# Four token-tiled boundary products, from two accumulators by chunk to one 512-column accumulator by token tile

**Profiler page.** The page is one execution under the profiler, slowest core; times in us unless marked ns, Lnnn a source line. Parts: engine busy times, 40 slices in busy tenths (PEclk is TensorE's granted clock), DMA queues, the critical chain, the costliest instruction groups (busy, mean ns, idle before and its releaser), DMA issues.

```text
span 1193.8 us, 18434 instructions
## 1 busy us (share of the span) xinstructions
PE 1176.6 (99%) x7048; PEld 1026.1 (86%) x7048; DVE 765.5 (64%) x1079; ACT 598.3 (50%) x875; POOL 144.7 (12%) x174
## 2 busy tenths in 40 slices
PE   7999999999999999999999999999999999999998
PEld 6999988888888887898878888888899978888886
DVE  6667545486877545564445677764668887777652
ACT  6765564444544344543434544444577656544441
POOL 1000000050122001211100112110101101111100
PEclk9999999999999999999999999999999999999999
DMA  8655345543555654645435455456436225555440
GB/s 323 237 195 194 108 141 179 195 153 142 211 181 208 228 191 153 229 155 189 163 131 214 152 190 199 176 198 225 149 142 212 72 91 206 206 198 180 176 176 35
DMA packets 32421, 212.03 MB, mean 178 GB/s; under 512 B 4233, under 2 KB 4893, under 8 KB 8168
## 3 DMA queue, kind: packets, MB, share of 16 engines
q1 hardware_dynamic: 29384, 201.68, 46.9%
q0 software_dynamic: 2688, 9.26, 2.1%
q10 hardware_dynamic: 288, 0.23, 0.1%
HBM read 210.08 MB, written 1.08 MB: 177 GB/s over the span
## 4 chain that ended last, share of the span: by engine, by line
PE 95%; DVE 2%; ACT 1%; issue 1%; POOL 1%; DMA 0%; DVEq 0%; POOLq 0%; ACTq 0%
PE acc L457 44%; PE acc L627 17%; PE aux L457 10%; PE acc L629 9%; PE acc L528 1%; PE acc L581 1%; PE acc L578 1%; PE acc L530 1%; PE acc L583 1%; PE acc L532 1%; PE acc L486 1%; PE aux L2730 1%; PE aux L2791 1%; PE aux L719 1%; PE aux L2335 1%
## 5 line engine op out<-in xcount | busy, mean ns | idle before, releaser
L430 ACT ACTIVATE wh<-raw 128x2048 fp32r<-128x2048 f32 x189 | 360.6, 1913 | 169.9 <-PE acc L457 127.0
L438 DVE TENSOR_TENSOR wl<-raw,wh 128x2048 fp32r<-128x2048 f32 x126 | 288.0, 2293 | 235.2 <-ACT wh L430 228.3
L627 PE MATMUL acc<-hx,wh 128*128 128x512 f32 x864 | 305.4, 399 | 0.0
L629 PE MATMUL acc<-hx,wl 128*128 128x256 f32 x864 | 242.7, 281 | 0.0
L627 PEld LDWEIGHTS acc<-hx,wh 128*128 128x128 f32 x864 | 162.4, 188 | 40.2
L457 PE MATMUL acc<-wh,hx 128*128 128x512 f32 x576 | 184.2, 395 | 0.0
L629 PEld LDWEIGHTS acc<-hx,wl 128*128 128x128 f32 x864 | 163.2, 189 | 0.0
L445 DVE TENSOR_TENSOR wl<-raw,wh 128x1024 fp32r<-128x1024 f32 x127 | 159.5, 1256 | 1.4 <-ACT wh L430 1.0
L457 PE MATMUL acc<-hx,wh 128*128 128x256 f32 x704 | 128.9, 285 | 0.0
L457 PEld LDWEIGHTS acc<-wh,hx 128*128 128x128 f32 x576 | 108.1, 188 | 23.5 <-issue 1.1
L457 PE MATMUL acc<-wl,hx 128*128 128x512 f32 x288 | 112.2, 389 | 0.0
(11 more groups left out here) (388 smaller groups left out, 1927.7 us busy)
## 6 DMA issues: line engine op xcount, KB each, us to landing
raw<-in_stream SPq DMA_DIRECT2D x189, 1024.0 KB, 4.8
bias_b<-in_bias POOLq DMA_DIRECT2D x6, 512.0 KB, 5.7
grow<-in_grows POOLq DMA_DIRECT2D x4, 512.0 KB, 4.3
nbias<-strip POOLq DMA_DIRECT2D x4, 512.0 KB, 4.5
x<-in_x SPq DMA_DIRECT2D x2, 512.0 KB, 4.0
raw<-in_stream SPq DMA_DIRECT2D x2, 512.0 KB, 6.3
y<-x SPq DMA_DIRECT2D x4, 256.0 KB, 2.0
s<-cums POOLq DMA_DIRECT2D x1, 512.0 KB, 4.0
```

Of the source, the lines that this page charges most:

```text
L430: nc.scalar.activation(wh[:, s, :], raw[:, s, :], ACT.Copy).then_inc(hi_ready, 1)
L438: nc.vector.tensor_tensor(wl[:, s, :], raw[:, s, :], wh[:, s, :].bitcast(F32), ALU.subtract).then_inc(lo_ready, 1)
L627: nc.tensor.matmul(out[:, :], wh[:, s, cols], hx[:, k].rearrange("p a n -> p (a n)"), start=(k == 0), stop=False, skip_group_check=True)
L629: last = nc.tensor.matmul(out[:, 0:SEQ], wl[:, s, cols], hh[:, k, :], start=False, stop=(k == KT - 1), skip_group_check=True)
```

**Timings so far.**

| | before |
|---|---|
| median of 3 runs | 1195.64 us (1195.27 to 1195.86) |
| the profiled execution | 1195.6 us, span 1193.8 us |
| PE busy | 1176.6 us (99%), 7048 matmuls |
| DVE busy | 765.5 us (64%) |
| ACT busy | 598.3 us (50%) |
| chain that ended last | PE 95%, DVE 2%, ACT 1%, issue 1%, POOL 1% |
| PE waiting for another engine, longest | 7.5 us, once, at the start |
| TensorE clock granted | 9 tenths or more in every slice |

**Task.**

```python
# part one
h = rms_norm(x, mlp_norm_g)
x = x + relu(h @ w_up) ** 2 @ w_down              # w_up 1024 x 4096
# part two, two layers; before the second layer the keys and values are made
kv = rms_norm_2(h, kv_norm) @ kv_w                # six slices of 256 columns: kc vc ks vs kw vw
...
normed = rms_norm_2(h, ffn_norm_pre[layer])
a, b = split(normed @ ffn_w_in[layer])            # 2 x 2816 columns
h = h + rms_norm_2((silu(a) * b) @ ffn_w_out[layer], ffn_norm_post[layer])
```

**Change tried.** In all four places the first two chunks are laid out as one matrix of 512 columns, half its depth in each chunk, and `early_w` multiplies them: one accumulator bank for each token tile, filled over both chunks. The readers follow: a copy, Silu or product that took one chunk's two token tiles takes one token tile of both chunks. The transposes of the second token tile are issued before the last low product of the first (`MID = 7`).

```diff
+MID = 7
...
-        def early_w(pe, c, g, n, t, mid=None):
+        def early_w(pe, c, g, ah, al, n, t, mid=None):
...
             for k in range(KT):
                 s, cols = (c + k // WKT).mod(SLOTS), slice(k % WKT * WW, (k % WKT + 1) * WW)
                 pe.wait_ge(tile_hi, 16 * n + KT * t + k + 1)
-                mm(out[:, :], hh[:, k, tok], wh[:, s, cols], start=(k == 0))
-                mm(out[:, :], hh[:, k, tok], wl[:, s, cols])
+                mm(out[:, :], ah[:, k, tok], wh[:, s, cols], start=(k == 0))
+                mm(out[:, :], ah[:, k, tok], wl[:, s, cols])
...
-        def early_n(pe, c, g, ah, al, n, t, mid=None):
...
-            for i, lo in (((0, 0), (0, 1), (1, 0), (1, 1)) if t else ((0, 0), (1, 0), (0, 1), (1, 1))):
-                part(i, lo)
+        def late_bank(engine, name, t):
+
+            if t:
+                engine.wait_ge(mm_done, START[name] + LATE)
+            else:
+                engine.wait_ge(wide_done, WIDE[name] + 1)
+            return acc[(GROUP[name] + t) % 2]
...
-            def up_copy(i):
-
-                act.wait_ge(mm_done, START["up"] + i + 1)
-                g = GROUP["up"] + i
-                a.activation(up_n[:, i].rearrange("p t n -> p (t n)"), acc[g % 2][:], ACT.Copy).then_inc(acc_out[g % 2], 1)
+            def up_copy(t):
+
+                bank = late_bank(act, "up", t)
+                a.activation(up_n[:, :, t, :], bank[:].rearrange("p (i n) -> p i n", i=LATE), ACT.Copy
+                             ).then_inc(acc_out[(GROUP["up"] + t) % 2], 1)
...
-                early_n(pe, i0, g0, hh, hl, m, 0, ((1, 1, 4), lambda: tile_pe(pe, m, m, 1)))
-                early_n(pe, i0, g0, hh, hl, m, 1)
+                early_w(pe, i0, g0, hh, hl, m, 0, (MID, lambda: tile_pe(pe, m, m, 1)))
+                early_w(pe, i0, g0, hh, hl, m, 1)
...
+    def late(m):
+
+        return [k_tiles(m, 0, k0, WKT, WW) for k0 in (0, WKT)]
+
+    ch += late(a["w_up"][0][:, CW * UP_LOOP:]) + [k_tiles(a["w_up"][0], CW * i) for i in range(UP_LOOP)]
```

More of the change, by code:

```diff
@@ L68 @@
     _g += GROUP_COUNT[_name]
-WIDE_COUNT = {"gates": 8, "out": 2, "down": 2, "ret": 8, "ret_out": 2, "ffn_out_0": 3, "nsa_out": 2, "ffn_out_1": 3}
+WIDE_COUNT = {"gates": 8, "out": 2, "up": 1, "down": 2, "ret": 8, "ret_out": 2, "ffn_in_0": 1, "ffn_out_0": 3,
+              "nsa": 1, "nsa_out": 2, "ffn_in_1": 1, "ffn_out_1": 3}
 WIDE = {}
@@ L554, in early_w @@
                 pe.wait_ge(tile_lo, 16 * n + KT * t + k + 1)
-                last = mm(out[:, :], hl[:, k, tok], wh[:, s, cols], stop=(k == KT - 1))
+                last = mm(out[:, :], al[:, k, tok], wh[:, s, cols], stop=(k == KT - 1))
                 if t and k == WKT - 1:
@@ L1295, in silu, with silu_n @@
                     a.activation(fsil[:, s % 2, :], fpre[:, s % 2, 0, :], ACT.Silu).then_inc(sil_out, 1)
[L1297 to L1301, removed]
+                def silu_n(t):
+                    bank = late_bank(act, name, t)
+                    a.activation(fsil_n[:, :, t, :], bank[:, 0:CW].rearrange("p (i n) -> p i n", i=LATE), ACT.Silu
+                                 ).then_inc(late_sil, 1)
                 silu_n(0)
@@ L1344, in _, with kn_take @@
                              scale=gains[:, 4, k:k + 1]).then_inc(norm_hi, 1)
[L1346 to L1350, removed]
+            def kn_take(t):
+                bank = late_bank(act, "nsa", t)
+                a.activation(kn[:, :, t, :], bank[:].rearrange("p (i n) -> p i n", i=2), ACT.Copy
+                             ).then_inc(acc_out[(GROUP["nsa"] + t) % 2], 1)
             def stage_hi(*chunks):
@@ L1794, in out_xn, with up_square @@
                 v.tensor_scalar(xn[:, t, :], x[:, t, :], stat[:, t, 7:8], None, ALU.mult).then_inc(xn_out, 1)
-            def up_square(i):
-                group_out(dve, GROUP["up"] + i)
-                r = up_n[:, i].rearrange("p t n -> p (t n)")
+            def up_square(t):
+                group_out(dve, GROUP["up"] + t)
+                r = up_n[:, :, t, :]
                 v.scalar_tensor_tensor(r, r, 0.0, r, ALU.max, ALU.mult).then_inc(up_sq, 1)
@@ L1989, in one, with late @@
                     v.tensor_tensor(ft[:, s % 2, :], fsil[:, s % 2, :], fpre[:, s % 2, 1], ALU.mult).then_inc(ft_ready, 1)
[L1991 to L1996, removed]
+                def late(t):
+                    dve.wait_ge(late_sil, TT * layer + t + 1)
+                    bank = late_bank(dve, name, t)
+                    v.tensor_tensor(ft_n[:, :, t, :], fsil_n[:, :, t, :], bank[:, CW:WW].rearrange("p (i n) -> p i n", i=LATE),
+                                    ALU.mult).then_inc(acc_out[(GROUP[name] + t) % 2], 1)
                 late(0)
@@ L2493, in _ @@
             tile_pe(pe, 0, 0, 0)
-            early_n(pe, c, g, hh, hl, 0, 0, ((1, 1, 0), lambda: tile_pe(pe, 0, 0, 1)))
-            early_n(pe, c, g, hh, hl, 0, 1)
+            early_w(pe, c, g, hh, hl, 0, 0, (MID, lambda: tile_pe(pe, 0, 0, 1)))
+            early_w(pe, c, g, hh, hl, 0, 1)
             c, g = c + LATE, g + LATE
@@ L2503, in up_turn @@
             def up_turn():
+                pe.wait_ge(up_sq, TT)
                 for i in range(LATE):
-                    pe.wait_ge(up_sq, i + 1)
                     for sub in range(2):
@@ L2561, in _ @@
             c0, g0 = START["ret"], GROUP["ret"]
-            early_w(pe, c0, g0, 1, 0, (4, lambda: tile_pe(pe, 1, 1, 1)))
-            early_w(pe, c0, g0, 1, 1)
+            early_w(pe, c0, g0, hh, hl, 1, 0, (4, lambda: tile_pe(pe, 1, 1, 1)))
+            early_w(pe, c0, g0, hh, hl, 1, 1)
             product_t(pe, c0 + 2, g0 + 2, hh, hl)
@@ L2622, in late_turn @@
             def late_turn(layer):
+                for t in range(TT):
+                    group_out(pe, GROUP[f"ffn_in_{layer}"] + t)
                 for i in range(LATE):
-                    group_out(pe, GROUP[f"ffn_in_{layer}"] + i)
                     for t in range(TT):
@@ L2632, in _ @@
             tile_pe(pe, 3, 3, 0)
-            early_n(pe, c, g, kvh, kvl, 3, 0, ((1, 1, 4), lambda: tile_pe(pe, 3, 3, 1)))
-            early_n(pe, c, g, kvh, kvl, 3, 1)
+            early_w(pe, c, g, kvh, kvl, 3, 0, (MID, lambda: tile_pe(pe, 3, 3, 1)))
+            early_w(pe, c, g, kvh, kvl, 3, 1)
             def turn_keys():
+                for t in range(TT):
+                    group_out(pe, GROUP["nsa"] + t)
                 for i in range(2):
-                    nsa_out_of(pe, ("ks", "kw")[i])
                     for s in range(2):
@@ L2959, in lay_out @@
     ch += wide(a["w_out"][0])
-    ch += [k_tiles(a["w_up"][0], CW * i) for i in list(range(UP_LOOP, UP_LOOP + LATE)) + list(range(UP_LOOP))]
+    def late(m):
+        return [k_tiles(m, 0, k0, WKT, WW) for k0 in (0, WKT)]
+    ch += late(a["w_up"][0][:, CW * UP_LOOP:]) + [k_tiles(a["w_up"][0], CW * i) for i in range(UP_LOOP)]
     ch += wide(a["w_down"][0])
@@ L2974, in ffn @@
         win, wout = a["ffn_w_in_2"][layer], a["ffn_w_out_2"][layer]
-        res = [k_tiles(np.concatenate([win[:, P * j:P * (j + 1)], win[:, FFN + P * j:FFN + P * (j + 1)]], axis=1), 0)
-               for j in list(range(FFN_LOOP, FFN_KT)) + list(range(FFN_LOOP))]
+        res = late(np.concatenate([win[:, P * FFN_LOOP:FFN], win[:, FFN + P * FFN_LOOP:]], axis=1))
+        res += [k_tiles(np.concatenate([win[:, P * j:P * (j + 1)], win[:, FFN + P * j:FFN + P * (j + 1)]], axis=1), 0)
+                for j in range(FFN_LOOP)]
         res += [k_tiles(wout, 0, WKT * i, WKT, WW) for i in range(5)]
@@ L2992, in lay_out @@
     q_w = of_heads(nsa[:, 0:D], 1)
-    for name in NSA_CHUNKS:
+    ch += late(np.concatenate([kv[:, CW * kv_at[n]:CW * (kv_at[n] + 1)] for n in ("ks", "kw")], axis=1))
+    for name in NSA_CHUNKS[2:]:
         if name in kv_at:
```

**After the run.** Run time stayed within half a per cent, down by 0.21%.

The changed kernel takes 1193.14 us (median of 14 runs, 1192.71 to 1193.95) against 1195.64 us before (14 runs), 2.5 us less; the ratio is 0.9979, 95% interval 0.9972 to 0.9987. The profiled execution took 1192.8 us, with a span of 1191.0 us, against 1193.8.

What follows compares the result with a forecast made beforehand. TensorE was taken to bound the kernel at the changed places: 11.71 - 10.88 = 0.83 us saved a boundary, 3.3 us over four, a little perhaps lost in sparse attention, giving 1192.6 us, range 1191.7 to 1194.3.

Steps and rivals of the forecast that it cites:

- TensorE sets the end there: At the four changed boundaries: TensorE bounds the kernel, so the saving of 0.83 us each, 3.3 us over four, is all on it.
- a little in sparse attention: In sparse attention, where other engines sometimes lead, a little of the 3.3 us saved may be lost again.
- the single product behind the second tile's transposes: At each boundary: one product of 0.23 us stands between those transposes and the first use of the second tile's high part.
- The strongest way to a slower kernel: Single product fails to cover second tile's hand-over: TensorE waits 1.3 us a boundary, 5.2 in all, 1197.5 us; slower 0.06.
- the loss at the start of the stretch: First gated projection: about 0.2 us lost early, first high parts coming at ScalarE's pace, 0.27 us each against 0.24.
- The range: Whole kernel: forecast time between 1191.7 and 1194.3 us, around 1192.6 us.
- The likeliest case: Whole kernel: faster by over 0.2%, chance 0.76.
- slots and banks: At the boundaries: first bank free earlier, second no later; first chunk's slot freed some 2 us later, two chunks before its successor.

**Why the prediction was right, and which term was off.**

**Main cause: the width of the products. Two of 256 columns cost more than one of 512.** Of the gain of 2.5 us, 2.2 us are the width. With the layout, the banks, the readers and the place of the transposes kept, and only each 512-column product issued as two of 256, the kernel took 1195.35 us, against 1195.64 before the change and 1193.14 with it. Products of 256 columns follow each other every 0.120 us, products of 512 every 0.227 us. In place of 96 narrow ones there are 48 wide ones, at four boundaries: 192 times 0.0133 us is 2.56 us. In the kernel with each wide product cut in two, the first 46 narrow products lost 0.11 us a boundary over count times interval, where the 23 wide ones lose 0.18; that takes 0.3 us back, and leaves 2.2. The other 0.3 us, 0.07 a boundary, are the new order and layout: they stand in the trace (a stretch of 12.51 us in place of 12.58) but are too small for the kernel's time to show. The difference of 0.0133 us also came out where it was measured alone, with the 384 wide products of the down projection cut in two: 4.8 us more, where 384 times 0.0133 us is 5.1. In the Trainium skill, the page "TensorE: Matmul & The Clock Gate", section "Back-to-back issue gap", gives 262 cycles for 256 columns and 518 for 512 at the full clock, for matmuls without their weight load; two of the first less one of the second would be 6 cycles, an estimate of 2.5 ns. These traces have 13.3 ns for this kernel's float32 products with a weight load each, so by that page's gap the change would have brought 0.5 us, an estimate, and the measurement decides.

**Right: TensorE sets the end there, so the saving reaches it.** The forecast was that the time saved on TensorE would all arrive, but for a little in sparse attention. The changed kernel gains 0.6 us in each of the four stretches, keeps it through the stages between them, retention and sparse attention included, and waits for the other engines as before: apart from the start, its three longest groups of waits are 1.1, 1.0 and 1.0 us in both traces.

**Right: the single product behind the second tile's transposes is enough.** The strongest way to a slower kernel was that TensorE would wait there some 1.3 us a boundary. It doesn't wait: the 25 products issued behind those transposes take 5.68 us, 0.227 each. Even with no product there at all the wait is 0.18 us a boundary and the kernel took 1193.80 us, so that way was over-priced about seven times; no measured time stood behind its 1.3 us.

**Off in size: the loss at the start of the stretch was counted as won back.** The forecast was 0.83 us a boundary and 3.3 in all, cut to 3.0 on the suspicion that sparse attention would lose some. It took all of 11.71 us before and set 48 times 0.227, 10.88 us, against it, as if the 0.19 us by which the old stretch exceeded 96 times 0.120 would go with the change; the reason given was that the high parts came at ScalarE's pace, 0.27 us each against 0.24 us of products. Pace is the smaller part, some 0.08 us. With the high part feeding 0.48 us of narrow products, the first 46 of them took 5.63 us, still 0.11 more than 46 times 0.120 (that is the kernel with each wide product cut in two). Most of the loss is the wait for the first high part, which a wide product behind it doesn't shorten: the changed kernel's first 23 products take 5.39 us, 0.18 over 23 times 0.2267. With eight further transposes to cover that wait they took 5.25 us. So old and new excess cancel, 0.19 against 0.18, and 0.63 us a boundary is left, 2.5 us in all. The range held the time because the error is only 0.2 us a boundary. Sparse attention took nothing: the stretch from the keys' first product to the transposes of the keys shortened by 0.63 us like the others, and the changed kernel's lead grew from 1.56 us ahead of the keys to 2.22 us at the boundary behind sparse attention. The 0.3 us taken off for it brought the forecast nearer to the measured time by luck. The likeliest case is borne out only narrowly: the gain of 0.21% is just over the 0.2% that it asked for, and its interval, 0.13 to 0.28%, lies on both sides of it.

**Right, and of no weight: slots and banks.** The forecast was that the first chunk's slot is freed later by the change and the first bank earlier. Neither shows in the time. In the up projection ScalarE copies the first bank at 295.36 us, 297.80 before. The chunk that takes the freed slot is rounded behind ScalarE's copy of the second bank in both: at 300.17 us behind the copy at 299.68, and before at 301.18 behind the copy at 300.68.

**What to carry to other kernels.**

Where TensorE is the bound and products with a weight load follow each other closely, count them: each pair of 256-column products that becomes one of 512 gave 0.013 us here, and turning 384 narrow products into 192 wide ones was worth 0.2% of this kernel, no more. Price the new stretch with everything the old one had at its start: take the old excess over count times interval apart into pace (ScalarE makes high parts more slowly than narrow products use them up) and first hand-over (TensorE waits for the first high part behind the transposes), and keep the hand-over unless the change puts work in front of it. One product of independent work behind a batch of transposes was enough to hide the hand-over to ScalarE.

**What the runs showed of the hardware that was not expected.**

The hand-over from eight transposes through ScalarE to the first product costs TensorE only 0.14 to 0.18 us when nothing covers it. Of that, some 0.04 us are a slightly slower interval of the products that follow: in the up projection, from the second product to the seventeenth, 15 intervals took 3.44 us uncovered (287.89 to 291.33 us) and 3.40 us with eight further transposes in front (290.31 to 293.71). The same 15 intervals of the second tile, whose hand-over is covered by one product, took 3.40 us too (294.27 to 297.67), though ScalarE was making high parts then as well (293.34 to 295.51). What makes the uncovered intervals longer, 0.229 us against 0.227, was not isolated.
